# The input rows handed over transposed, six input tiles multiplied before the root is known, and the feed-forward's first gate tiles copied out before their root

## What was changed

x is handed over transposed, in four chunks of four channel tiles, and the gains as columns; both are layout alone. Per chunk ScalarE makes the high part of x times gain and the squares of x, VectorE the low part, and TensorE sums the squares by products with ones. The gate tile and six input tiles (of the eight of the first pair of heads) are multiplied from this input without the root, and v, q, k and the gates are multiplied by the root afterwards. Between those tiles VectorE adds the two parts, multiplies by the root, and the two are split again, for tiles seven and eight and all later phases. GpSimd no longer scales, and the store of the transposed x is gone. In the feed-forward the first two gate tiles are copied out of their banks without the root, which is spread after both tiles and multiplied in later. The output projection of the cross attention waits for each bank by itself, and its addition stands ahead of the next weight split. The diff, cut to its core:

```diff
-            xp = a["x_prompt"].rearrange("b (t p) d -> (b t) p d", p=P)
-            sp.dma_start(xrow0[:, 0, :], xp[0]).then_inc(x_in[0], 16)
-            sp.dma_start(blob[:, 0:P], a["blob"][:, 0:P]).then_inc(x_in[0], 16)
-            sp.dma_start(xrow1[:], a["x_sample"].rearrange("b t d -> (b t) d")).then_inc(x_in[2], 16)
...
+            def x_load(c):
+                sp.dma_start(xT[:, 4 * c:4 * c + 4, :], a["x"][:, 4 * c:4 * c + 4, :]).then_inc(x_in[c], 16)
+            x_load(0)
...
             load(p_gate, 0, 0, gate_src, a["w_if"])
+            for c in range(1, 4):
+                x_load(c)
...
-            def by_gain(k):
-                pc.run(nc.gpsimd.tensor_tensor(xtmp[:, k % 14, :], xT[:, k, :], gains[:, k:k + 1].broadcast_to([P, NT]), ALU.mult))
...
-            for k in range(1, KT, 2):
-                pc.sync()
-                nc.gpsimd.tensor_tensor(xtmp[:, k % 14, :], xtmp[:, k % 14, :], xrb[:], ALU.mult).then_inc(x0_odd, 1)
...
+            gp.wait_ge(x0_lo, 4)
             load_c(0)
...
+            gp.wait_ge(gemm_done, p_ml.conv(0, 6))
             nc.gpsimd.memset(mqpad[:], 0.0).then_inc(m_mem, 1)
...
-            nc.scalar.activation(xsq[0][:], xrow0[:, 0, :], ACT.Square, accum_out=xss[:, 0:1]).then_inc(x0_step, 1)
-            x_copy(0)
...
-            nc.scalar.activation(xu[:], xms[:], ACT.Ln).then_inc(x0_step, 1)
-            act.wait_ge(x0_step, 1 + x0_ln)
-            nc.scalar.activation(xr[:], xu[:], ACT.Exp, scale=-0.5).then_inc(x0_step, 1)
...
+            act.dma_start(gains[:], a["gains"]).then_inc(gains_in, 16)
+            act.wait_ge(ones_set, 1)
+            nc.scalar.activation(xub[:, 0:P], ones[:], ACT.Square)
+            act.wait_ge(gains_in, 16)
+            for c in range(4):
+                act.wait_ge(x_in[c], 16)
+                for k in range(4 * c, 4 * c + 4):
+                    last = nc.scalar.activation(xuh[:, k, :], xT[:, k, :], ACT.Copy, scale=gains[:, k:k + 1])
+                last.then_inc(x0_hi, 1)
+                nc.scalar.activation(xs[:, 4 * c:4 * c + 4, :], xT[:, 4 * c:4 * c + 4, :], ACT.Square).then_inc(x0_sq, 1)
+                if c == 0:
+                    hi(p_gate, 0, 0, 0, gate_src)
             hi(p_ml, 0, 0, 0, src256(p_ml.slot(0), 0))
...
-            for m in range(KT // 2):
-                act.wait_ge(x0_even, m + 1)
-                act.wait_ge(x0_odd, m + 1)
-                at_ = 2 * m % 14
-                nc.scalar.activation(xh[:, 2 * m:2 * m + 2, :], xtmp[:, at_:at_ + 2, :], ACT.Copy).then_inc(x0_hi, 1)
...
                 act.wait_ge(gemm_done, 1)
-                nc.scalar.activation(gT[:], G[0][0:16, 0:NT], ACT.Identity, bias=bif[:]).then_inc(evac_done[0], 1)
+                nc.scalar.activation(gT[:], G[0][0:16, 0:NT], ACT.Copy).then_inc(evac_done[0], 1)
+
+            def x_root():
+                act.wait_ge(ms_ready, 1)
+                nc.scalar.activation(xub[:], xmsb[:], ACT.Ln).then_inc(ln_ready, 1)
+                act.wait_ge(ln_ready, 1)
+                nc.scalar.activation(xrb[:], xub[:], ACT.Exp, scale=-0.5).then_inc(r_ready, 1)
+
+            def x_hi(c):
+                act.wait_ge(x0_r, c + 1)
+                nc.scalar.activation(xh[:, 4 * c:4 * c + 4, :], xs[:, 4 * c:4 * c + 4, :], ACT.Copy).then_inc(x0_fhi, 1)
...
             def first_step(j):
                 if j == 0:
+                    x_root()
                     gates_out()
-                if j == 2:
+                if 3 <= j < 7:
+                    x_hi(j - 3)
+                if j == 4:
...
+            for j in range(2, 4):
+                hi(p_up[0], 0, 1, j, src256(p_up[0].slot(1), j % 2))
+            root(4, fms, fu, fr)
+            for t in range(2):
+                up_evac(0, 0, t)
...
+            dve.wait_ge(gains_in, 16)
+            for c in range(4):
+                dve.wait_ge(x_in[c], 16)
+                dve.wait_ge(x0_hi, c + 1)
+                dve.wait_ge(x0_sq, c + 1)
+                for k in range(4 * c, 4 * c + 4):
+                    last = nc.vector.scalar_tensor_tensor(xul[:, k, :], xT[:, k, :], gains[:, k:k + 1], xuh[:, k, :].bitcast(F32),
+                                                          ALU.mult, ALU.subtract)
+                last.then_inc(x0_lo, 1)
+                if c == 1:
                     lo(p_gate, 0, 0, 0, gate_src)
-                dve.wait_ge(x0_hi, m + 1)
-                dve.wait_ge(x0_even, m + 1)
-                at_ = 2 * m % 14
-                nc.vector.tensor_tensor(xl[:, 2 * m:2 * m + 2, :], xtmp[:, at_:at_ + 2, :], xh[:, 2 * m:2 * m + 2, :].bitcast(F32),
-                                        ALU.subtract).then_inc(x0_lo, 1)
             nc.vector.engine_nop().then_inc(xn_ready, 4)
+            dve.wait_ge(sq_used, 1)
+            nc.vector.tensor_scalar(xmsb[:], B[2][:, 0:NT], 1.0 / D, EPS, ALU.mult, ALU.add).then_inc(ms_ready, 1)
             lo(p_ml, 0, 0, 0, src256(p_ml.slot(0), 0))
...
+            def by_r(buf, ts):
+                for t in ts:
+                    dve.wait_ge(evac_done[p_ml.bank(t)], p_ml.evacs(0, t) + 1)
+                return nc.vector.tensor_tensor(buf[:], buf[:], xrb[:].unsqueeze(1).broadcast_to([P, 2, NT]), ALU.mult)
...
+            def x_sum(c):
+                at_ = slice(4 * c, 4 * c + 4)
+                dc.run(nc.vector.tensor_tensor(xs[:, at_, :], xuh[:, at_, :].bitcast(F32), xul[:, at_, :].bitcast(F32), ALU.add))
...
+            def x_scale(c):
+                at_ = slice(4 * c, 4 * c + 4)
+                nc.vector.tensor_tensor(xs[:, at_, :], xs[:, at_, :], xrb[:].unsqueeze(1).broadcast_to([P, 4, NT]), ALU.mult).then_inc(x0_r, 1)
...
+            def x_lo(c):
+                dve.wait_ge(x0_fhi, c + 1)
+                dve.wait_ge(x0_r, c + 1)
+                at_ = slice(4 * c, 4 * c + 4)
+                nc.vector.tensor_tensor(xl[:, at_, :], xs[:, at_, :], xh[:, at_, :].bitcast(F32), ALU.subtract).then_inc(x0_flo, 1)
...
+                if j == 1:
+                    for c in range(4):
+                        x_sum(c)
                 if j == 2:
...
+                    dc.run(nc.vector.tensor_tensor(xrb[:], xrb[:], xub[:], ALU.mult))
+                    dc.sync()
+                    dve.wait_ge(evac_done[0], 1)
+                    dc.run(nc.vector.tensor_tensor(gT[:], gT[:], xrb[0:16], ALU.mult))
+                    dc.sync()
+                    dve.wait_ge(params_in, PARAMS)
+                    nc.vector.tensor_scalar(gT[:], gT[:], bif[:], None, ALU.add).then_inc(x0_g, 1)
+                    x_scale(0)
+                if j == 3:
+                    by_r(mv, (0, 1)).then_inc(x0_v, 1)
+                    x_lo(0)
+                    x_scale(1)
...
-                if j == 3:
+                if j == 4:
+                    x_lo(1)
+                    x_scale(2)
...
-                if j == 4:
+                if j == 5:
+                    x_lo(2)
+                    x_scale(3)
+                    dc.run(by_r(mq, (2, 3)))
+                if j == 6:
+                    x_lo(3)
...
+                    if gemm and (attn or j):
+                        lo(p_ml, i, j // 2, j, src256(p_ml.slot(j // 2), j % 2))
                     if gemm and not attn:
                         first_step(j)
-                    if gemm and (attn or j):
...
             for j in range(6):
+                if j >= 2:
+                    xo_add(j - 2)
                 if j < 4:
                     lo(p_xo, 0, j // 2, j, xo_src(j))
                 if j >= 2:
-                    xo_add(j - 2)
                     xg_lo(j - 2)
...
-            mean(3, fms, NT)
-            newton(3, fms, fu, fr)
...
+            def first_out(t):
+
+                dve.wait_ge(gemm_done, p_up[0].conv(0, t + 1))
+                nc.vector.tensor_copy(fg[:, t, :], G[p_up[0].bank(t)][:, 0:NT]).then_inc(evac_done[p_up[0].bank(t)], 1)
+
+            def first_scale(t):
+                dve.wait_ge(evac_done[p_up[0].bank(t)], p_up[0].evacs(0, t) + 1)
+                nc.vector.tensor_tensor(fg[:, t, :], fg[:, t, :], fr[:], ALU.mult).then_inc(f_g, 1)
+            first_out(0)
+            first_out(1)
+            lo(p_up[0], 0, 1, 2, src256(p_up[0].slot(1), 0))
+            mean(4, fms, NT)
+            lo(p_up[0], 0, 1, 3, src256(p_up[0].slot(1), 1))
+            newton(4, fms, fu, fr)
+            for t in range(2):
+                first_scale(t)
+                up_sig(0, 0, t)
...
-            def x_tiles(s):
-                if s >= 6:
...
-                if k % 2 == 0:
-                    pe.wait_ge(x0_lo, k // 2 + 1)
-                for out, weights in ((gate_out, gate_wh), (ml_out, wh[ml_half])):
-                    mm(out, weights[:, k, :], xh[:, k, :], start=k == 0, stop=False)
-                    mm(out, weights[:, k, :], xl[:, k, :], start=False, stop=False)
+            for c in range(4):
+                pe.wait_ge(x0_sq, c + 1)
+                for k in range(4 * c, 4 * c + 4):
```

(200 more changed lines are left out.)

57 lines of the change are left out of this document (1 added, 56 removed).

## What the kernel has to compute

```python
xn = rms_norm(x, norm_mix)                     # x * rsqrt(mean(x*x) + eps) * gain
q_m, k_m, v_m, o_m, if_pre, q_a, k_a, v_a, g_m, g_a = split(xn @ w_in)
gates = if_pre + b_if                          # 16 columns: input and forget gates
h_m, C, n, m = mlstm_chunkwise(q_m, k_m, v_m, gates, C0, n0, m0)
...
x = x + u @ w_out                              # u: gated sum of both branches
x = x + cross_attend(rms_norm(x, norm_xattn), mem_k, mem_v, w_xq, w_xo)
xf = rms_norm(x, norm_ffn)
x = x + (silu(xf @ w_ffn_gate) * (xf @ w_ffn_up)) @ w_ffn_down
y = rms_norm(x, norm_final)
```

## Where the time went without the edit

| what | value |
|---|---|
| median of three runs | 1988.19 us |
| profiled execution, its own time | 1986.79 us |
| its span | 1984.9 us |
| TensorE (PE) busy | 1932.8 us, 97% of the span |
| VectorE (DVE) busy | 1164.2 us, 59% |
| ScalarE (ACT) busy | 732.9 us, 37% |
| GpSimd (POOL) busy | 164.8 us, 8% |
| granted TensorE clock, mean | 0.989 of full |
| share of the chain that ended last on PE | 90% |

### One profiled run, no edit

The page is one execution under the profiler, slowest core; times in us unless marked ns, Lnnn a source line. Parts: engine busy times, 40 slices in busy tenths (PEclk is TensorE's granted clock), DMA queues, the critical chain, the costliest instruction groups (busy, mean ns, idle before and its releaser), DMA issues.

```text
span 1984.9 us, 39898 instructions
## 1 busy us (share of the span) xinstructions
PE 1932.8 (97%) x16122; PEld 1866.8 (94%) x16122; DVE 1164.2 (59%) x1456; ACT 732.9 (37%) x883; POOL 164.8 (8%) x221
## 2 busy tenths in 40 slices
PE   6999999999999999999999899999999999999996
PEld 5988998999999998999998899999999999999996
DVE  5365566443666656665665766666534666666443
ACT  4343444344333232243443533333233333333333
POOL 3010011111000000008300300000000000000000
PEclk8999999999999999999999999999999999999998
DMA  7334425444887799665467344444444444444442
GB/s 266 153 99 171 172 91 217 155 165 167 303 315 299 277 351 354 258 248 199 165 223 265 106 165 159 164 169 156 146 174 168 170 163 166 169 169 151 173 147 106
DMA packets 51713, 383.79 MB, mean 193 GB/s; under 512 B 6179, under 2 KB 6979, under 8 KB 31763
## 3 DMA queue, kind: packets, MB, share of 16 engines
q1 hardware_dynamic: 46242, 364.44, 49.7%
q0 software_dynamic: 4896, 18.13, 3.0%
q10 hardware_dynamic: 496, 0.11, 0.0%
HBM read 369.78 MB, written 12.88 MB: 193 GB/s over the span
## 4 chain that ended last, share of the span: by engine, by line
PE 90%; ACT 3%; DVE 3%; DMA 1%; issue 1%; POOL 0%; ACTq 0%; DVEq 0%; SPq 0%; POOLq 0%
PE bank L1999 21%; PE bank L2007 20%; PE bank L2000 20%; PE bank L2011 7%; PE bank L2513 5%; PE bank L2512 5%; PE bank L2517 5%; PE bank L2250 2%; PE bank L2254 2%; PE bank L2251 2%; PE bank L2015 2%; ACT w_hi L761 2%; DVE w_lo L1220 1%; DMA raw<-w_in_dram 1%; POOL f_sum L741 0%
## 5 line engine op out<-in xcount | busy, mean ns | idle before, releaser
L1220 DVE TENSOR_TENSOR w_lo<-raw,w_hi 128x2048 fp32r<-128x2048 f32 (+3 forms) x281 | 597.3, 2127 | 458.1 <-ACT w_hi L761 452.9
L1999 PE MATMUL bank<-xn_hi,w_hi 128*128 128x288 f32 x3056 | 831.3, 300 | 10.2 <-DVEq L1866 4.4
L2000 PE MATMUL bank<-xn_lo,w_hi 128*128 128x288 f32 x3056 | 825.4, 296 | 0.0
L761 ACT ACTIVATE w_hi<-raw 128x2048 fp32r<-128x2048 f32 (+3 forms) x281 | 494.4, 1761 | 724.6 <-PE bank L2007 469.4
L1999 PEld LDWEIGHTS bank<-xn_hi,w_hi 128*128 128x128 f32 x3056 | 578.2, 189 | 21.4 <-issue 12.3
L2000 PEld LDWEIGHTS bank<-xn_lo,w_hi 128*128 128x128 f32 x3056 | 577.4, 189 | 0.0
L2007 PE MATMUL bank<-xn_hi,w_lo 128*128 128x288 f32 x3120 | 447.9, 296 | 2.5 <-DVE w_lo L1220 2.5
L2007 PEld LDWEIGHTS bank<-xn_hi,w_lo 128*128 128x128 f32 x3120 | 424.4, 188 | 3.2 <-DVE w_lo L1220 2.7
L2512 PE MATMUL bank<-f_hi,w_hi 128*128 128x288 f32 x704 | 191.4, 296 | 0.0
L2513 PE MATMUL bank<-f_lo,w_hi 128*128 128x288 f32 x704 | 190.8, 297 | 0.0
L2512 PEld LDWEIGHTS bank<-f_hi,w_hi 128*128 128x128 f32 x704 | 132.5, 188 | 0.1
(11 more groups left out here) (437 smaller groups left out, 1828.7 us busy)
## 6 DMA issues: line engine op xcount, KB each, us to landing
raw<-w_in_dram SPq DMA_DIRECT2D x44, 2048.0 KB, 8.5
raw<-w_ffn_gate_dram SPq DMA_DIRECT2D x22, 2048.0 KB, 8.4
raw<-w_ffn_up_dram SPq DMA_DIRECT2D x22, 2048.0 KB, 8.3
raw<-w_ffn_down_dram SPq DMA_DIRECT2D x32, 1408.0 KB, 6.0
raw<-cache_k_dram SPq DMA_DIRECT2D x64, 512.0 KB, 5.6
raw<-cache_v_dram SPq DMA_DIRECT2D x64, 512.0 KB, 6.1
raw<-w_out_dram SPq DMA_DIRECT2D x8, 2048.0 KB, 9.3
w_pm_raw<-w_proj_m_dram SPq DMA_DIRECT2D x8, 1024.0 KB, 7.2
```

The costliest lines, as they stand in the source:

```text
L761: nc.scalar.activation(like(wh[ph.half(c)], src), src, ACT.Copy).then_inc(hi_ready, 1)
L1220: nc.vector.tensor_tensor(like(wl[ph.half(c)], src), src, like(wh[ph.half(c)], src).bitcast(F32), ALU.subtract).then_inc(slot_read[ph.slot ...
L1999: mm(out, wh[half][:, k, :], rh[:, k, 0:n], start=k == 0, stop=False)
L2000: mm(out, wh[half][:, k, :], rl[:, k, 0:n], start=False, stop=False)
```

## Expected

The prediction took TensorE, busy 97% of the span, to bound the kernel. Gains of 15 us at the start, 0.5 in feed-forward and 1.5 in the output projection, about 17 us, gave 1971 us, 8 in 10 between 1964 and 1978.

## On the chip

Run time went down by 0.71%.

The changed kernel took 1974.49 us (median of 4 runs, 1969.21 to 1975.37) against 1987.48 us (4 runs, 1983.86 to 1989.92): ratio 0.9929, 95% interval 0.9914 to 0.9944, 13 us faster. Its profiled execution took 1974.4 us, with a span of 1972.8 us against 1984.9 us.

The account below looks back on a forecast made before the run.

Parts of the forecast that it names:

- The start: Start of the kernel: second input tile 17 us earlier than 45.40 us, less 2 us for the clock, so 15 us.
- ScalarE set the pace at 2.6 us a quarter of x: Start: four copies and one square per quarter on ScalarE, about 2.6 us a quarter, 11 us with the gate weights.
- TensorE's square products fitting between: Start: 16 plain-fp32 square products cost TensorE about 8 us and fit between ScalarE's work, last split finished near 18 us.
- a second tile near 28 us: Start: after the gate's low half and a whole tile of 6.3 us, the second tile starts near 28 us.
- 2 us for a low clock: Start: 2 us taken off the 17 us gain, for a clock that may be low there.
- VectorE's new work: Between first tiles: sum, scaling and splitting add about 4 us per 6.3 us tile, beside a 2.1 us low half; barely fits.
- The feed-forward: The 4.4 us wait on the root goes but comes back as up tiles' banks come free late; 0.5 us gained.
- The projection before it: Output projection before the feed-forward: finer waits gain 1.5 us.
- the sum of 17 us: Whole kernel: start 15 us, feed-forward 0.5 us and output projection 1.5 us, about 17 us in all.
- The slower side: First eight tiles: TensorE stays at 0.24 us a product, 42 us more, ending near 2013 us; slower given 0.03.

Follow-up runs that it names:

- the late parts: Changed kernel with the cross attention's output projection and the feed-forward's first gate tiles as in the kernel before: 1976.8 us, beside 1973.64 us of the changed kernel.

## Looking back

### Why the prediction was right in its direction and range, and four microseconds too hopeful

**The main cause: six tiles and the gates no longer wait for the root.** With x handed over transposed but all eight tiles waiting for the scaled input, the second input tile started at 44.2 us and the kernel took 1984.7 us; with six tiles multiplied from x times gain alone, it started at 31.2 us (31.9 us in a second execution) and the kernel took 1973.6 us on the same chip. These 11.1 us are most of the 14.0 us between the changed kernel and the kernel before (1987.6 us) in that comparison; the late parts, put back alone to what they were before, cost 3.2 us. Taking away the transposes, the copies and GpSimd's scaling, though much work, gave by subtraction about nothing (2.9 us for that kernel in all, against 3.2 us for the late parts), and 0.6 to 1.8 us in its one trace, since VectorE's adding, scaling and splitting behind the root ended about as late: its split for the first tile at 41.8 us, against 40.8 us in the kernel before.

**The start, forecast 15 us earlier, came 14.2 us earlier.** The forecast had ScalarE set the pace at 2.6 us a quarter of x, with TensorE's square products fitting between, and a second tile near 28 us, plus 2 us for a low clock. ScalarE's copy and square were near the estimates (its four copies 1.81 us, its square 1.15 us), and the square products cost 7.8 us at 1.94 us a quarter, as estimated (8 us), and 9.8 us with the slow first quarter. But they don't fit between: squares and gate products together take TensorE 3.0 us a quarter, more than ScalarE's 2.76 us, so that TensorE finished the gate tile at 24.8 us while VectorE's last split was done by 18.8 us. This step of the forecast was wrong, and cost about 1 us of the start. The 2 us for the clock was needed: the first eight square passes took 3.98 us instead of 1.94.

**VectorE's new work fits, as forecast.** Between the tiles it made four sums, four scalings and four splits of 1.35 us each, a tile took 6.4 us, and from 20 to 75 us neither trace of the changed kernel has a wait of TensorE.

**The feed-forward was under-sized.** TensorE used to wait 4.4 us there for a gate tile's bank that the root held up. The forecast said that this wait would come back at the up tiles' banks, all but 0.5 us of it. It did come back there, as 3.4 us; but the 1.1 us in which TensorE waited for GpSimd's sum went too, and the lead there grew by 1.8 us (from 10.3 to 12.1 us), in a second execution by 3.0 us, with less of a low clock behind the wait (0.83 against 0.74 from 1130 to 1140 us). The projection before it gave 1.4 us, where 1.5 was forecast.

**What failed is the sum of 17 us: it carried the start's lead to the end unchanged.** The gains where they arise sum to 17.4 us (14.2, 1.4 and 1.8), so a start that was forecast 0.8 us too long and a feed-forward forecast 1.3 us too short nearly cancelled, which is luck; 13.0 us arrived. In the trace 4.5 us of the lead over the kernel before went between 285 and 385 us, in stretches with a granted clock of 0.83 and 0.68; in a second execution of the same kernel the lead at 385 us was 10.3 us, with its low stretches behind other mLSTM passes. More went in the decode part, 0.9 us in the first trace and 2.6 us in the second: TensorE stood 1.9 and 2.1 us near 690 us for nothing that the profile shows, where the kernel before stood 1.1 us at 806 us. That stop near 690 us is in all three traces of kernels with the early start and in none of the three without it, so it seems to come with the change. What causes either loss was not tried. The slower side, TensorE at 0.24 us a product through the first tiles, did not come: the tiles after the start ran at 0.13 us.

### What to carry to other kernels

Where a norm's root is a factor of each token, multiply the first tiles by the unscaled input and put the root on their results: the root, its correction and the scaling and splitting behind it then leave the path, 13 us at the start here, while the layout change beside it gave little alone. Put the side product on the engine with room, then count that engine's own pace: here the sums of squares made TensorE, not ScalarE, the slow one. When a wait on a late factor is taken away, follow the same engine's queue to the next bank that it has to free: 3.4 of 4.4 us stood there.

### What was not expected of the hardware

**VectorE beside GpSimd.** A scale of 128x288 with two inputs, before beside GpSimd and after without it (min/median/max in ns). Before:

```profile
L655 POOL TENSOR_TENSOR x_scaled<-xT,gains x8: 657/864/1178, 20.2 to 31.2; 128x288 f32<-128x288 f32 x8
L1262 DVE SCALAR_TENSOR_TENSOR x_scaled<-xT,gains,x_r_rows x8: 505/917/1149, 22.3 to 36.5; 128x288 f32<-128x288 f32 x8
```

After, the same kind of operation:

```profile
L1196 DVE SCALAR_TENSOR_TENSOR x_first_lo<-xT,gains,x_first_hi x16: 508/514/519, 8.4 to 18.3; 128x288 fp32r<-128x288 f32 x16
```

Seven of the eight before ran while GpSimd multiplied and took 0.92 to 1.15 us; the eighth began at 36.52 us, when GpSimd's last multiplication had ended (35.61 us), and took 505 ns, as all 16 do after the change (508 to 519 ns). The Trainium skill, "GPSIMD Engine Reference", section "Specifications", says that GpSimd shares its SBUF interfaces with VectorE where VectorE has two SBUF inputs; the two rows agree.

**The clock at the start.** The granted clock is shown as 1.00 from 0 to 30 us of the changed kernel, and yet the first square passes ran at half the pace (3.98 us for eight, later 1.94); in the second execution the gate products after them were still 0.24 us apart, later 0.13. So the first products ran at 1.2 GHz, by their durations, after idle stretches of 8.7 and 8.4 us. The trace's own list of granted stretches has an entry only from 12.3 us on in the first execution and from 14.2 us on in the second, where the products' pace doubles; before that the 1.00 stands for no entry, and the durations decide. The Trainium skill, "TensorE: Matmul & The Clock Gate", section "Terms", gives the gate's two rates as "4/8 = half-rate, 8/8 = full"; the durations agree with that.

**The same wait with and without a fall.** At the border between mLSTM and MoBA TensorE waits 2.83 us in both executions of the changed kernel. In the first the clock fell and the 16 products behind the wait took 4.21 us, in the second it stayed at 1.00 and they took 2.40 us.
